# Expert share applied at the accumulation, a rearranged end of the last expert and of the final norm, and spare TensorE matmuls, in a two-layer encoder kernel

### What is the reference?

```python
def swiglu(h, w_gate, w_up, w_down):
    return (jax.nn.silu(h @ w_gate) * (h @ w_up)) @ w_down

def moe_swiglu(h, router, w_gate, w_up, w_down):
    t = h.reshape(b * s, d)                       # 256 x 1024
    logits = (t @ router).astype(jnp.float32)     # 8 experts
    top_v, top_i = lax.top_k(logits, 2)
    gates = jax.nn.softmax(top_v, axis=-1)
    combine = jnp.sum(jax.nn.one_hot(top_i, 8, dtype=jnp.float32) * gates[..., None], axis=1)
    y = jnp.zeros((b * s, d), jnp.float32)
    for e in range(8):
        ye = swiglu(t, w_gate[e], w_up[e], w_down[e])   # inner width 3584
        y = y + combine[:, e:e + 1] * ye
    return y

for l in range(2):
    x = x + concat(DiffAttn(rmsnorm(x)), MLA(rmsnorm(x))) @ w_out[l]
    x = x + (dense swiglu, inner width 2816, if l == 0 else moe_swiglu)(rmsnorm(x))
return rmsnorm(x, norm_final)                     # 256 x 1024 float32
```

### Which lines change?

The share of an expert is no longer applied to its 128 slots (a pair of one-column matmuls per expert into `slot_gate`, and a scale in `y_hi` and `y_lo`), but to the tokens when VectorE adds the scattered result to `x`. In the last expert, the sixth step's activations are turned in the middle of its down columns, into the other half of the activation buffer; the last down columns are done one 512-column half after the other, each half is taken out on its own into the buffers of `g`, and the scatter of the first half stands among the matmuls of the second. The flag is read before the last expert. The final norm is now `ending`: ScalarE sums all squares in four parts, one for each group added; the left half of the output is gained by VectorE, scaled by ScalarE and stored from ScalarE's queue, the right half goes through VectorE and SyncE's queue. At the start the two loads of norm weights are issued ahead of SyncE's load of `x`. TensorE gets 8 spare matmuls there, 18 after the router's logits and 5 after the ranks.

```diff
@@ SyncE
-            sp.dma_start(x[:, 0, :], x_v[:, 0, :]).then_inc(x_loaded[0], 16)
             for i, norm_w in enumerate((norm_mix, norm_ffn)):
                 sp.dma_start(gain_rows[i * DEPTH * KC:(i + 1) * DEPTH * KC, :],
                              norm_w.rearrange("l (c p) -> (l c) p", p=P)).then_inc(gain_rows_loaded, 16)
+            sp.dma_start(x[:, 0, :], x_v[:, 0, :]).then_inc(x_loaded[0], 16)
...
             for t in range(TOKS):
-                sp.wait_ge(h_ready, FINAL_H + 2 * (t + 1))
-                sp.dma_start(out_v[:, t, :], h[:, t, :]).then_inc(out_stored, 16)
-            sp.wait_ge(out_stored, 16 * TOKS)
+                sp.wait_ge(right_done, t + 1)
+                sp.dma_start(out_v[:, t, 512:], h[:, t, 512:]).then_inc(out_stored, 16)
+            sp.wait_ge(out_stored, 16 * 2 * TOKS)
@@ ScalarE
-                        sc.activation(y_hi[:, half * 512:(half + 1) * 512], bank[5 + half], ACT.Copy,
-                                      scale=slot_gate[:, 0:1]).then_inc(y_hi_ready, 1)
+                        sc.activation(y_hi[:, half * 512:(half + 1) * 512], bank[5 + half], ACT.Copy).then_inc(y_hi_ready, 1)
+
+                def y_out_last():
+
+                    for half in range(2):
+                        sc.wait_ge(y_summed, 2 * (e0 // EXPERTS) + half + 1)
+                        sc.activation(last_hi[:, half * 512:(half + 1) * 512], bank[5 + half], ACT.Copy).then_inc(y_hi_ready, 1)
...
-                    sc.activation(slot_gate[:, :], bank[5][:, S:S + 1], ACT.Copy)
...
+            def ending(e0):
+
+                for g in range(4):
+                    t, half = g % 2, g // 2
+                    sc.wait_ge(scatter_added, (e0 + EXPERTS) * 4 + g + 1)
+                    sc.activation(arena[:, g * 512:(g + 1) * 512], x[:, t, half * 512:(half + 1) * 512], ACT.Square, scale=D ** -0.5,
+                                  accum_out=sum_parts[:, t, half:half + 1]).then_inc(part_squared, 1)
+                for t in range(TOKS):
+                    sc.wait_ge(row_summed, t + 1)
+                    sc.activation(norm_sd[:, t:t + 1], mean_sq[:, t:t + 1], ACT.Sqrt, bias=eps_t[:, 0:1]).then_inc(row_sd, 1)
+                for t in range(TOKS):
+                    sc.wait_ge(row_r, t + 1)
+                    sc.wait_ge(half_gained, t + 1)
+                    left = h[:, t, 0:512]
+                    sc.activation(left, left, ACT.Copy, scale=norm_r[:, t:t + 1]).then_inc(left_done, 1)
+                    sc.wait_ge(left_done, t + 1)
+                    sc.dma_start(out_v[:, t, 0:512], h[:, t, 0:512]).then_inc(out_stored, 16)
+
             sc.wait_ge(flag_ready, 1)
             some_over = sc.value_load(over_i[0:1, 0:1], min_val=0, max_val=1)
-            with sc.If(some_over == 1):
+            experts(MOE_UNIT, MOE_TILE, DENSE_STEPS, DENSE_STEPS * TOKS, 0)
+            root_table()
+            with sc.If(some_over == 0):
+                ending(0)
+            with sc.Else():
                 experts(MOE_UNIT + EXPERTS * EXPERT_UNITS, MOE_TILE + EXPERTS * EXPERT_TILES,
                         DENSE_STEPS + EXPERTS * STEPS, DENSE_STEPS * TOKS + EXPERTS * STEPS, EXPERTS)
-                sc.wait_ge(x_added, 14)
-            root_table()
-            norm(4)
+                root_table()
+                ending(EXPERTS)
@@ VectorE
-                        ve.scalar_tensor_tensor(out=y_lo[:, part], in0=bank[5 + half], scalar=slot_gate[:, 0:1],
-                                                in1=y_hi[:, part].bitcast(F32), op0=ALU.mult, op1=ALU.subtract).then_inc(y_lo_ready, 1)
+                        ve.tensor_tensor(lo[:, part], bank[5 + half], hi[:, part].bitcast(F32), ALU.subtract).then_inc(y_lo_ready, 1)
+
+                def add_part(e, g):
+                    ve.wait_ge(scattered, (e + e0) * 4 + g + 1)
+                    t, half = g % 2, g // 2
+                    xs = x[:, t, half * 512:(half + 1) * 512]
+                    ve.scalar_tensor_tensor(out=xs, in0=bank[SCATTER_BANKS[g]], scalar=col(share, t, e), in1=xs,
+                                            op0=ALU.mult, op1=ALU.add).then_inc(scatter_added, 1)
...
+                flag = None
+                if not e0:
+                    ve.wait_ge(flag_ready, 1)
+                    flag = ve.value_load(over_i[0:1, 0:1], min_val=0, max_val=1)
...
+            def ending(e0, add_part):
...
+                for g in range(4):
+                    add_part(g)
                 ve.wait_ge(scatter_added, (e0 + EXPERTS) * 4 + 4)
+                sum_row(0)
+                gain_left(0)
+                sum_row(1)
+                gain_left(1)
+                inverse(0)
+                inverse(1)
+                right(0)
+                right(1)
...
-            with ve.If(some_over == 1):
-                experts(MOE_UNIT + EXPERTS * EXPERT_UNITS, MOE_TILE + EXPERTS * EXPERT_TILES,
-                        DENSE_STEPS + EXPERTS * STEPS, DENSE_STEPS * TOKS + EXPERTS * STEPS, EXPERTS, rank[1])
-            norm(4)
-            scaled(4, 1)
+            with ve.If(some_over == 0):
+                ending(0, add_part)
+            steps_done[0] = chained
+            with ve.Else():
...
@@ TensorE
+            def keep_running(n):
+
+                for _ in range(n):
+                    pe.matmul(bank[7][:, 0:P], ident[:, :], before[:, :], start=True, stop=True)
+
             pe.wait_ge(consts, CONSTS)
+            keep_running(8)
             pe.wait_ge(gain_rows_loaded, 16 * 2)
...
             ins.then_inc(routed_ps, 1)
+
+            keep_running(18)
             pe.wait_ge(mask_ready, 1)
...
+            keep_running(5)
...
                     for t in range(TOKS):
-                        pe.transpose(bank[5][:, t * P:(t + 1) * P], pick[:, t, :].bitcast(F32), ident[:, :])
-                    for t in range(TOKS):
-                        col = share[:, t, e:e + 1] if isinstance(e, int) else share[:, t, bass.ds(e, 1)]
-                        ins = pe.matmul(bank[5][:, S:S + 1], pick[:, t, :].bitcast(F32), col, start=(t == 0), stop=(t == TOKS - 1))
+                        ins = pe.transpose(bank[5][:, t * P:(t + 1) * P], pick[:, t, :].bitcast(F32), ident[:, :])
                     ins.then_inc(pick_turned, 1)
...
+                        down(step, 8, 1, (5, 6), FB // P, False, False,
+                             between=(1, (e * STEPS + (STEPS - 3) + (fb0 + 3), 1, (2,), FB // P)))
...
+                def finish_last(e, place, scatter_half):
+
+                    pe.wait_ge(aT_lo_ready, e * STEPS + (tok0 + STEPS))
+                    for half in range(2):
+                        w = slice(half * 512, (half + 1) * 512)
+                        for c in range(FB // P):
+                            pe.wait_ge(lo_ready, place.used(c))
+                            r = place.ring(c)
+                            ins = product(bank[5 + half][:, :], aT[1][0][:, c, :], aT[1][1][:, c, :],
+                                          w_hi[r][:, w], w_lo[r][:, w], False, c == FB // P - 1)
+                            if half == 1 and c < FB // P - 1:
+                                ins.then_inc(unit_used, 1)
+                            if half == 1 and c == 2:
+                                scatter_half(0)
+                        ins.then_inc(y_summed, 1)
+                    pe.wait_ge(y_summed, 2 * (e0 // EXPERTS) + 2)
+                    pe.sem_inc(unit_used, 1)
```

More of the change, by code:

```diff
@@ L91 @@
 ROUTED_H = DEPTH * HEAD_PARTS
-FINAL_H = ROUTED_H + 4
 IN_TILES = ((3 * DA_COLS, REST), (0, DA_COLS), (DA_COLS, DA_COLS), (2 * DA_COLS, DA_COLS))
@@ L203, in encoder @@
         g_hi, g_lo = (a[:, :].rearrange("p (c s) -> p c s", c=KC) for a in g_flat)
+        last_hi, last_lo = (a[:, :] for a in g_flat)
         y_hi = sb("y_hi", [P, D], F32R)
@@ L321, in encoder @@
         pickT = sb("pickT", [P, TOKS, P], F32R)
-        slot_gate = sb("slot_gate", [P, 1])
+        sum_parts = sb("sum_parts", [P, TOKS, 2])
         psum = ctx.enter_context(nc.psum_tensor("psum", [P, 8, 512], F32))
@@ L372, in encoder @@
         pick_turned, pickT_ready = sem("pick_turned"), sem("pickT_ready")
+        y_summed, part_squared, row_summed, row_sd = (sem("y_summed"), sem("part_squared"), sem("row_summed"),
+                                                      sem("row_sd"))
+        half_gained, row_r, left_done, right_done = sem("half_gained"), sem("row_r"), sem("left_done"), sem("right_done")
         y_hi_ready, y_lo_ready, scattered, scatter_added = (sem("y_hi_ready"), sem("y_lo_ready"), sem("scattered"),
@@ L587, in norm @@
                 if k:
-                    sc.wait_ge(x_added, {1: 4, 2: 8, 3: 12, 4: 13}[k])
+                    sc.wait_ge(x_added, 4 * k)
                 else:
@@ L707, in silu_of, with act_hi @@
                 ins.then_inc(silu_ready, 1)
-            def act_hi(count, toks, banks, chunks):
+            def act_hi(count, toks, banks, chunks, at=0):
                 for t in range(toks):
```

(108 more changed lines are left out.)

15 lines of the change are left out of this document (4 added, 11 removed).

### Where does the old version spend its time?

One profiled execution on the slowest core, in us unless ns is written; L12 is line 12 of the kernel. 1 busy time (PEld: TensorE's weight loads), 2 busy tenths in 40 slices (PEclk: granted clock), 3 DMA queues, 4 the chain that ended last, 5 costly groups with the idle time before them and its releaser, 6 DMA issues.

```text
span 1449.3 us, 19723 instructions
## 1 busy us (share of the span) xinstructions
PE 1403.6 (97%) x6619; PEld 1167.4 (81%) x6619; DVE 1158.8 (80%) x1359; ACT 998.4 (69%) x1270; POOL 1.6 (0%) x13
## 2 busy tenths in 40 slices
PE   7999999999889999999999999999999999999995
PEld 6777888887678888888788888878888888888884
DVE  6774655466876997987999899799989979989995
ACT  6475444453847876887788787777778777778783
POOL 0000000000000000000000000000000000000000
PEclk9999999999988999999999999999999999999998
DMA  8424554465068998998899799889979989998960
GB/s 289 173 72 162 206 200 145 141 226 188 1 240 330 382 374 312 368 383 310 332 394 387 281 389 384 306 329 399 384 286 389 376 307 379 385 357 303 390 235 31
DMA packets 155093, 417.50 MB, mean 288 GB/s; under 512 B 4992, under 2 KB 10912, under 8 KB 147104
## 3 DMA queue, kind: packets, MB, share of 16 engines
q1 hardware_dynamic: 154896, 416.37, 76.8%
q10 hardware_dynamic: 144, 0.52, 0.1%
HBM read 415.84 MB, written 1.05 MB: 288 GB/s over the span
## 4 chain that ended last, share of the span: by engine, by line
PE 90%; DVE 4%; issue 2%; SPq 1%; ACT 1%; DMA 1%; DVEq 0%; ACTq 0%
PE psum L1310 27%; PE psum L1312 27%; PE psum L1311 27%; PE psum L1582 2%; PE psum L1512 2%; DVE w_lo L877 1%; DMA w_ukv<-in_mla_w_ukv 1%; PE psum L1474 1%; PE psum L1498 1%; DVE x L1232 0%; SPq L418 0%; PE psum L1395 0%; PE psum L1633 0%; PE psum L1431 0%; PE psum L1423 0%
## 5 line engine op out<-in xcount | busy, mean ns | idle before, releaser
L877 DVE TENSOR_TENSOR w_lo<-raw,w_hi 128x1024 fp32r<-128x1024 f32 (+2 forms) x454 | 527.4, 1206 | 108.0 <-ACT w_hi L583 104.5
L583 ACT ACTIVATE w_hi<-raw 128x1024 fp32r<-128x1024 f32 (+2 forms) x454 | 462.4, 1048 | 131.0 <-PE psum L1312 126.2
L877 DVE TENSOR_TENSOR w_lo<-arena,w_hi 128x1024 fp32r<-128x1024 f32 x336 | 392.4, 1219 | 28.4 <-ACT w_hi L583 25.5
L583 ACT ACTIVATE w_hi<-arena 128x1024 fp32r<-128x1024 f32 x336 | 345.7, 1059 | 46.3 <-PE psum L1312 43.5
L1310 PE MATMUL psum<-w_hi,g_hi 128*128 128x512 f32 x928 | 367.7, 396 | 4.0 <-DVE w_lo L877 2.9
L1312 PE MATMUL psum<-w_hi,g_lo 128*128 128x512 f32 x928 | 362.1, 390 | 0.0
L1311 PE MATMUL psum<-w_lo,g_hi 128*128 128x512 f32 x928 | 361.5, 390 | 0.0
L1310 PE MATMUL psum<-w_hi,y_hi 128*128 128x512 f32 x568 | 222.1, 391 | 2.5 <-DVE y_lo L1077 2.5
L1312 PE MATMUL psum<-w_hi,y_lo 128*128 128x512 f32 x568 | 221.6, 390 | 0.0
L1311 PE MATMUL psum<-w_lo,y_hi 128*128 128x512 f32 x568 | 221.1, 389 | 0.0
L1310 PEld LDWEIGHTS psum<-w_hi,g_hi 128*128 128x128 f32 x928 | 175.3, 189 | 39.3 <-DVE w_lo L877 3.8
(11 more groups left out here) (192 smaller groups left out, 913.8 us busy)
## 6 DMA issues: line engine op xcount, KB each, us to landing
raw<-in_moe_w_gate SPq DMA_DIRECT2D x28, 2048.0 KB, 9.9
raw<-in_moe_w_up SPq DMA_DIRECT2D x28, 2048.0 KB, 9.7
arena<-in_moe_w_up SPq DMA_DIRECT2D x28, 2048.0 KB, 9.8
arena<-in_moe_w_down SPq DMA_DIRECT2D x28, 2048.0 KB, 9.5
arena<-in_moe_w_gate SPq DMA_DIRECT2D x28, 2048.0 KB, 9.5
raw<-in_moe_w_down SPq DMA_DIRECT2D x28, 2048.0 KB, 9.3
raw<-in_w_in SPq DMA_DIRECT2D x6, 2048.0 KB, 13.6
raw<-in_ffn_w_gate SPq DMA_DIRECT2D x5, 2048.0 KB, 8.1
```

The costliest lines, as they stand in the source:

```text
L583: sc.activation(dst, src, ACT.Copy).then_inc(hi_ready, 1)
L877: ve.tensor_tensor(lo, src, hi, ALU.subtract).then_inc(lo_ready, 1)
```

### What were the times without the change?

| what | value |
|---|---|
| median of 3 runs | 1450.46 us (1449.93 to 1451.65) |
| profiled execution | 1451.0 us, span 1449.3 us |
| TensorE matmul busy | 1403.6 us, 97% |
| VectorE busy | 1158.8 us, 80% |
| ScalarE busy | 998.4 us, 69% |
| mean granted TensorE clock | 0.987 of full speed |
| HBM | 415.84 MB read, 288 GB/s over the span |

### Faster or slower?

The kernel now needs 0.62% less time.

| what | before | after |
|---|---|---|
| median of 5 runs | 1451.02 us (1449.93 to 1454.25) | 1442.42 us (1440.36 to 1444.33) |
| ratio, 95% interval | | 0.9938 (0.9924 to 0.9952) |
| profiled execution, span | 1451.0, 1449.3 us | 1444.33, 1442.5 us |
| mean granted clock of that execution | 0.987 | 0.987 |
| mean granted clock of the other four | | 0.991 to 0.994 |

The account below looks back on a forecast made before the run. The prediction took TensorE to bound the kernel nearly everywhere, counting its own time and the gaps at the ends. Start 0.3, routing 3.5, experts 2.4 and tail 5.7 made 11.9 us, so 1438.6 us from 1450.46, range 1434.5 to 1444.

Parts of the forecast that it names:

- the rearranged end: Tail of the kernel: mid-step turning, early take-out, branch issue, squares, split rows and two store queues save 5.7 us together.
- the clock at the routing: Routing and first gather: 18 and 5 spare matmuls lift the clock from 0.50, returning about 3.5 us.
- the experts' 2.4: Each of eight experts drops its pair of one-column matmuls, about 0.3 us each, 2.4 us, all on TensorE's path.
- 0.7 for taking out the first half early: Tail, last expert: taking out the first half of the output early saves about 0.7 us.
- the start's 0.3 us: Start: spare matmuls may speed the first products, but the chain runs through w_ukv's transfer, not brought forward; 0.3 us.
- Turning the activations in mid-step: Tail, last expert: turning in mid-step hides the copy and VectorE's 0.70 us, 1.5 us together.
- Branch, squares and split rows: Tail: most of 2.81 us of issue behind the branch goes; squares by part, split rows, two store queues give 1 us.
- the way to a slower time: Routing: 18 spares at half clock delay ranks and gather, new branches cost as before; could end at 1454 us; slower 0.02.

Follow-up runs that it names:

- the second trace: The kernel after, unchanged, timed and traced again on another chip: 1444.18 us, ratio 0.9959 (0.9945 to 0.9973).

### Why was the prediction right on the time and wrong in three of its terms?

The forecast was 1438.6 us, 11.9 us less than 1450.46, within 1434.5 to 1444; measured were 1442.42 us beside 1451.02, 8.6 us less. Some 70% of the gain came, and from two places: the rearranged end and the clock at the routing. The missing 3.3 us are about the three terms that gave nothing, the experts' 2.4, 0.7 for taking out the first half early and the start's 0.3 us. The range was met narrowly: timed again on another chip, the same kernel took 1444.18 us, just outside it.

**Main cause, first part: the end.** With the rearranged end alone the kernel took 1444.6 us against 1450.1, 5.5 us faster. In the traces the stretch behind the last copy of the turned pick is 124.9 and 125.0 us in the two kernels with the old end and 119.9 to 120.3 us in the six traces with the new one. The forecast had 5.7 us, in four terms. Turning the activations in mid-step: forecast 1.5, measured 1.5 (from the start of the sixth step's down products to the first product of the last ones, 7.5 against 5.9 us). Branch, squares and split rows: forecast 2.5 + 1, of which the 2.5 is most of the 2.81 us that VectorE stood behind the branch, measured 3.3 us (from the last addition to the end of the span, 11.5 against 8.2). Taking out the first half of the expert's output early: forecast 0.7, measured under 0.1 (from the first of the last down products to the last addition 10.57 and 10.54 us). That step failed since VectorE works in order: the additions of the first half stand behind the second half's subtraction, for which VectorE waited 2.97 us, so all four still ran in one piece of 2.72 us after 1431.57, though the first half's scatter was done by 1429.6.

**Main cause, second part: the clock at the routing.** Without the 18 and 5 spare matmuls the kernel took 1448.5 us against 1450.1 (ratio 0.9983), with them 1442.4 against 1451.0 (0.9938) and, timed again, 1444.2 against 1450.3 (0.9959): 3.5 to 6.5 us apart by the ratios. The forecast had 3.5. The mechanism was as forecast: the gather takes 3.6 instead of 6.9 us, the first gate products start at 1.00, and from the moment the routing mask is there to the first turned `pick` it takes 18.3 to 19.9 us in the four traces with these spares, 23.1 to 23.6 in the four without. The size depends on when the clock comes back. In one trace the spares ran at half clock all through (7.1 us) and pushed the ranks 2.7 us past the mask, the very thing that was named as the way to a slower time; from the mask to the first turned `pick` it was still 3.3 us shorter than before. In another the clock came back early in them, and it was 4.9 us shorter. The Trainium skill, page "TensorE: Matmul & The Clock Gate", section "Part 1: The HAM clock gate (the "warmup" mystery)", says that the throttled state is the default and activity lifts it, and that the number of matmuls run at the low clock before it lifts varies between runs of the same kernel; both traces agree, with 0.50 and 0.78 as the mean clock of the same 6 us of the same kernel.

The times leave this second part less firm than the traces do. The kernel with the end alone, and the one with the end, the new order of loads and all spare matmuls, but the share on the slots, have the ratios 0.9956 (0.9940 to 0.9973) and 0.9953 (0.9939 to 0.9967), on two chips: beside the end alone the spares show no gain in them, though the routing in the second one's trace was 4.4 us shorter, from the mask to the first turned `pick`. So 3.3 to 4.9 us at the routing is what the traces show, and what of it reaches the end is known only to a few us.

**The step that failed: the experts, 2.4 us.** The pair of one-column matmuls that each expert drops was taken at 0.3 us and "all on TensorE's path". Locally it gave back more, 0.44 us. But TensorE does not set the pace everywhere: twice in the eight experts it runs dry, where VectorE's loop over pairs goes round and VectorE stands 3.0 us and more after its additions. TensorE comes there 0.44 us earlier per expert and just waits longer; besides, the addition with a share takes 0.742 instead of 0.677 us, four times, in front of that gap. The wait grew from 1.5 to between 1.7 and 2.9 us in all five traces with the share at the accumulation, and behind it the clock fell for a few us, which costs 1.7 us each time: in all five at the first turn, in one of them at the second too. In none of the three traces with the share on the slots did it fall there. That it is the longer wait that brings the drop fits this and is not shown by itself. In the trace after, the seven experts saved 7 x 0.44 = 3.1 us and lost 1.5 us in the two waits and 1.7 us by the clock. So the kernel before with the share moved alone took 1451.6 us against 1450.1 (ratio 1.0007, 0.9991 to 1.0023), and the kernel after with only the share put back took 1442.9 us where the kernel after took 1444.2 on the same chip, equal within the intervals. The seven experts are 871.3 us before and 871.2 after. The 2.4 us are 0, for which the profile before had shown the reason: its two waits of 1.5 us for `w_lo` in a stretch that the forecast called TensorE's.

**The start, 0.3 us.** It was forecast that spare matmuls and the order of loads give almost nothing there, since the chain runs through the transfer of w_ukv. Right that this transfer absorbs any gain: with spare matmuls and x first, the early products ran 2.3 us ahead and TensorE then waited 3.8 us. Wrong that the landing stays: what needs it began at 33.2 to 34.7 us in the five traces with spare matmuls at the start, against 32.4 to 32.7 in the three without. In the trace after, this put the first attention's products 0.9 us later, a cost where 0.3 us of gain was forecast. The stretch grew by 2.0 us, but the other 1.1 us came between 70 and 80 us, where the mean clock was 0.66 against 0.83 before. It was 1.00 there in five of the other six traces, three of them with spare matmuls at the start, so this part is not shown to be the change's. A kernel with x loaded first again landed w_ukv latest, so x's place in the order does not explain the landing; the cause is open.

Summed over the trace after: +2.0 (start) - 0.2 - 3.7 (routing) - 0.1 (experts) - 4.8 (end) = -6.8 us, which is 1442.5 - 1449.3. The median of its runs is 1.9 us below this execution. Their mean clock of 0.991 to 0.994 against 0.987 says that the other four spent less time at the low clock; that some of this was at the routing fits the second trace, but no trace of those four was taken.

### What carries over to other kernels?

Work taken from the busiest engine pays only up to the next place where that engine waits for another; look for such waits, even of 1.5 us, in the stretch itself, since they swallow what was saved ahead of them and can cost the clock as well. Spare matmuls ahead of a serial stretch of matmuls pay in full only if they end before the data are there: count them at half clock, not at full. Here they still paid 3.3 us when they ran 2.7 us past the data. An engine's own order decides whether an early half can be used early: give the consumer's instructions the order in which the halves come.

### What did the runs show of the hardware that was not expected?

At the two turns of VectorE's loop, waits of 1.3 to 1.5 us left TensorE's clock at 1.00 (six of six), and six waits of 1.9 to 2.9 us were followed by some us at 0.50, with 1.7 us lost each time, though TensorE was busy before and after; four others of 1.7 to 2.5 us, all at the second turn, left it at 1.00. The length of the wait does not decide it alone: near 142 us all eight traces have a wait of 1.57 us, and in two of them, one that of the kernel before, the clock fell some 2 us behind it (mean 0.83 between 142 and 152 us, 1.00 in the other six). Such drops also came and went near 75 us (in three of the eight traces, that of the kernel before among them) and near 370 us (in five). VectorE stood for 3.0 to 4.2 us at the turn of its long loop, at fourteen of sixteen turns with nothing to wait for that the profile shows, in the kernel before (3.3 us) as in the one after (3.7 us). Two executions of the same program differed by 1.6 us from the mask to the first turned `pick`, with mean clocks of 0.83 and 0.89 between 420 and 450 us, and the kernel with the share alone spread over 9.7 us (1447.0 to 1456.7) where the kernel before spread over 5.9 us (1448.2 to 1454.1) on the same chip.
